# Making an expert's slot list as the first work of the expert two ahead of it, and passing over empty slots in the gather

## The diff under test

The list's matmuls move to the front of an expert's work on TensorE, and the sum to just behind the one-hot on VectorE. The turning of the gathered rows waits for one list more. The token numbers are made with an offset of -4096 that the sum adds back, so that a slot without a token holds row 4096; the gather has a bound of 511 and passes over rows beyond it.

```diff
+NOTOK = 4096
...
-            it(tokc[:, :, 1:2], [[P, TT], [0, 1]], 0, 0).then_inc(s.consts.sem, 1)
+            it(tokc[:, :, 1:2], [[P, TT], [0, 1]], -NOTOK, 0).then_inc(s.consts.sem, 1)
...
         def list_dve(dve, s, pair, p):
             dve.wait_ge(*s.tok_mm.at(2 * pair + p + 1))
             after(dve, s.xg_in[p], 16 * pair)
-            nc.vector.tensor_scalar(tok[:, p, :], bank[7][:, 0:1], bank[7][:, 1:2], None, ALU.add).then_inc(s.tok_made.sem, 1)
+            nc.vector.tensor_scalar(tok[:, p, :], bank[7][:, 0:1], bank[7][:, 1:2], float(NOTOK), ALU.add, ALU.add).then_inc(s.tok_made.sem, 1)
...
             pool.indirect_dma_start(out=xg[:, p, :], out_offset=None, in_=s.u[:, :],
-                                    in_offset=bass.IndirectOffsetOnAxis(ap=tok[:, p, :], axis=0)
+                                    in_offset=bass.IndirectOffsetOnAxis(ap=tok[:, p, :], axis=0),
+                                    bounds_check=SEQ - 1, oob_is_err=False
                                     ).then_inc(s.xg_in[p].sem, 16)
...
-        def rows_pe(pe, s, pair, p):
+        def rows_pe(pe, s, pair, p, next_listed):
...
-            pe.wait_ge(*s.tok_made.at(2 * pair + p + 1))
+            pe.wait_ge(*s.tok_made.at(2 * pair + p + 1 + next_listed))
...
         def expert_pe(pe, s, pair, p, last=False):
             e, q = 2 * pair + p, 1 - p
+            more = not (isinstance(pair, int) and pair == PAIRS - 1)
+            if more:
+                list_pe(pe, s, pair + 1, p)
             gate_up(pe, s, pair, p, 0, p, 2)
             if not last:
-                rows_pe(pe, s, pair + p, q)
+                rows_pe(pe, s, pair + p, q, more)
...
                 gate_up(pe, s, pair, p, 2, q, 0)
-            if not (isinstance(pair, int) and pair == PAIRS - 1):
-                list_pe(pe, s, pair + 1, p)
             pe.wait_ge(*s.h_made.at(e + 1))
...
                 one_hot(dve, s, pair + 1, p)
+                list_dve(dve, s, pair + 1, p)
...
-            if not (isinstance(pair, int) and pair == PAIRS - 1):
-                list_dve(dve, s, pair + 1, p)
...
-            rows_pe(pe, s, 0, 0)
+            rows_pe(pe, s, 0, 0, True)
```

## What the kernel has to compute

```python
SEQ, D_MODEL, N_EXPERTS, TOP_K, D_FF_EXPERT = 512, 1024, 16, 2, 512

def grouped_moe(u, router_w, router_bias, w_gu, w_down):
    tok = u.reshape(-1, D)
    aff = jax.nn.softmax((tok @ router_w).astype(f32), axis=-1)
    ...                      # best group of 4 experts, then the top 2 in it: comb (tokens x experts)
    out = jnp.zeros_like(tok)
    for e in range(N_EXPERTS):
        gate, up = jnp.split(tok @ w_gu[e], 2, axis=-1)
        out = out + comb[:, e:e + 1] * ((jax.nn.silu(gate) * up) @ w_down[e])
    return out.reshape(B, S, D)
```

## The kernel as it stood

| | before |
|---|---|
| median of 3 runs | 1640.94 us (1638.69 to 1645.2) |
| profiled execution's own time | 1636.06 us |
| its span | 1634.3 us |
| TensorE matmul busy | 1293.1 us (79%) |
| VectorE busy | 1111.3 us (68%) |
| ScalarE busy | 761.9 us (47%) |
| mean DMA rate | 218 GB/s |
| indirect gathers of xg (L875) | 32, 4.1 to 9.3 us to landing |
| one-hot (L854) | 32, 684 ns each |

### One profiled run, no edit

One profiled execution on the slowest core, in us unless ns is written; L12 is line 12 of the kernel. 1 busy time (PEld: TensorE's weight loads), 2 busy tenths in 40 slices (PEclk: granted clock), 3 DMA queues, 4 the chain that ended last, 5 costly groups with the idle time before them and its releaser, 6 DMA issues. The chain is left out here.

```text
span 1634.3 us, 18079 instructions
## 1 busy us (share of the span) xinstructions
PE 1293.1 (79%) x6537; PEld 1025.4 (63%) x6537; DVE 1111.3 (68%) x1210; ACT 761.9 (47%) x836; POOL 188.4 (12%) x257
## 2 busy tenths in 40 slices
PE   1499968349999999339768999999933999999950
PEld 0377747137777777238766788887822777777730
DVE  5568665648889888475644556555375699898846
ACT  0223212217777777423322444446121677777732
POOL 2011110200000000120000112111030000000012
PEclk9899989569999999659957999999965999999975
DMA  8467763229999999722401222231421799999942
GB/s 304 186 233 243 247 228 118 92 79 351 380 364 389 388 392 389 274 77 80 131 5 52 91 78 91 81 120 41 161 98 69 271 381 393 390 394 387 396 180 87
DMA packets 107407, 356.01 MB, mean 218 GB/s; under 512 B 7746, under 2 KB 16062, under 8 KB 107342
## 3 DMA queue, kind: packets, MB, share of 16 engines
q1 hardware_dynamic: 82920, 268.47, 43.7%
q0 software_dynamic: 19568, 69.78, 12.3%
q10 hardware_dynamic: 4854, 16.88, 2.5%
HBM read 329.89 MB, written 25.21 MB: 217 GB/s over the span
## 5 line engine op out<-in xcount | busy, mean ns | idle before, releaser
L945 DVE TENSOR_TENSOR w_lo<-raw,w_hi 128x2048 fp32r<-128x2048 f32 x189 | 433.4, 2298 | 86.9 <-ACT w_hi L939 86.8
L939 ACT ACTIVATE w_hi<-raw 128x2048 fp32r<-128x2048 f32 x189 | 362.4, 1918 | 89.5 <-PE bank L205 74.5
L203 PE MATMUL bank<-w_lo,xe_hi 128*128 128x512 f32 x512 | 212.8, 416 | 7.6 <-DVE xe_lo L902 7.3
L204 PE MATMUL bank<-w_hi,xe_lo 128*128 128x512 f32 x512 | 204.6, 400 | 0.0
L205 PE MATMUL bank<-w_hi,xe_hi 128*128 128x512 f32 x512 | 204.3, 399 | 0.0
L198 DVE TENSOR_TENSOR w_lo<-raw,w_hi 128x2048 fp32r<-128x2048 f32 x37 | 84.9, 2300 | 150.1 <-ACT w_hi L193 149.6
L193 ACT ACTIVATE w_hi<-raw 128x2048 fp32r<-128x2048 f32 x37 | 70.4, 1908 | 155.0 <-PE bank L205 154.3
L203 PE MATMUL bank<-u_lo,w_hi 128*128 128x512 f32 x320 | 134.1, 419 | 7.0 <-DVE q L1619 3.6
L205 PE MATMUL bank<-u_hi,w_hi 128*128 128x512 f32 x320 | 128.9, 403 | 0.0
L204 PE MATMUL bank<-u_hi,w_lo 128*128 128x512 f32 x320 | 128.8, 403 | 0.0
L318 DVE SCALAR_TENSOR_TENSOR acc<-ada,silu_c,acc 128x1024 f32<-128x1024 f32 x88 | 112.4, 1277 | 12.4 <-DMA ada<-in_ada_w_dram 7.7
(11 more groups left out here) (255 smaller groups left out, 2439.1 us busy)
## 6 DMA issues: line engine op xcount, KB each, us to landing
raw<-in_w_gu_dram SPq DMA_DIRECT2D x128, 1024.0 KB, 7.9
raw<-in_w_down_dram SPq DMA_DIRECT2D x64, 1024.0 KB, 8.3
ada<-in_ada_w_dram POOLq DMA_DIRECT2D x64, 512.0 KB, 5.6
scratch_y<-ye ACTq DMA_DIRECT2D x32, 512.0 KB, 7.4
ada<-in_ada_w_dram SPq DMA_DIRECT2D x32, 512.0 KB, 3.7
raw<-in_conv_w_in_dram SPq DMA_DIRECT2D x12, 1024.0 KB, 10.2
rows<-scratch_mods POOLq DMA_DIRECT2D x12, 512.0 KB, 5.0
raw<-in_w_kv_dram SPq DMA_DIRECT2D x6, 1024.0 KB, 9.1
```

The costliest lines, as they stand in the source:

```text
L203: nc.tensor.matmul(o, lh, rl, start=start, stop=False)
L204: nc.tensor.matmul(o, ll, rh, start=False, stop=False)
L939: nc.scalar.activation(w_hi[:, hslot, :], raw[:, slot, :], ACT.Copy).then_inc(hi_done, 1)
L945: nc.vector.tensor_tensor(w_lo[:, slot, :], raw[:, slot, :], w_hi[:, hslot, :].bitcast(F32), ALU.subtract).then_inc(lo_done, 1)
```

## On the chip

Slower: a run takes 12.4% more time than it did.

With the change the kernel takes 1844.09 us (median of 4 runs, 1838.87 to 1844.71) against 1639.82 us before, taken beside it: a ratio of 1.1244, 95% interval 1.1191 to 1.1298. It is 12.4% slower, 204 us.

The account below looks back on a forecast made before the run. The prediction took TensorE to bound the expert loop. From 1641 us it added 154 for stalls and 45 for the fallen clock, and took off 2 for earlier gathers: 1838 us, range 1785 to 1870.

Parts of the forecast that it names:

- TensorE sets the pace of the expert loop: In the expert loop TensorE is busy 19.82 of 20 us, so fewer gathered bytes buy almost nothing.
- the rival that the DMA sets the pace: Expert loop: fewer bytes save 0.6 us in each of 32 experts, ending at 1621 us; faster by over 0.5%: chance 0.03.
- The one-hot cannot be early: Between experts, VectorE makes it only after its last subtraction, following ScalarE's copy, which begins when TensorE finishes the expert before.
- The stall: At an expert's start TensorE stands still some 5.5 us for the one-hot; 28 stalls, 154 us.
- The clock: Behind each gap TensorE runs 3 to 4 us at half clock, losing 1.5 to 2 us; about 45 us over 28 experts.
- The give-back of 2 us: At a layer's first gather, the earlier list and passed-over rows give back a few us, entered as 2 in the sum.

## Afterwards

### Why the prediction was right

The main cause: with the list in front of an expert's first block, TensorE stands still at the start of 28 experts until VectorE has made the one-hot. Its wait for the one-hot grew by 139 us, and the granted clock, which falls in each of these gaps, cost about 57 us more. With the one-hot made one expert earlier and the list left in front, the kernel took 1639.78 us, against 1844.09 us with the change and 1638.02 us for the kernel before beside that run.

- TensorE sets the pace of the expert loop, so a stall of TensorE is paid in full and saved gather bytes are worth nothing: right. With 8.4 MB fewer gathered and no stall the ratio to the kernel before was 1.0015 (0.9991 to 1.0039); the rival that the DMA sets the pace had asked for 1621 us.
- The one-hot cannot be early, because it stands on VectorE behind a subtraction that waits for ScalarE's copy into a w_hi buffer which TensorE frees only with the last block of the expert before: right, and each step of that chain is seen in the trace after the change (copy 1.91, subtraction 2.29, one-hot 0.68 us).
- The stall, forecast as 5.5 us in each of 28 experts and 154 us in all: a little too large. TensorE's wait for the one-hot rose from 12.0 to 150.9 us, 139 us or 4.96 us an expert. The forecast had put 0.35 us down for hand-overs between engines, and the trace of one expert leaves 0.04 us for them (4.92 us from TensorE's last matmul to the list, of which copy, subtraction and one-hot are 4.88). It had also counted the list's own 0.25 us as lost, which TensorE spent before as well, in another place. With the gap filled with matmuls whose result nobody uses, so that the clock stayed up and only the stall was left, the kernel was 146 us slower than before; the interval of that ratio, 1.0846 to 1.0943, is 139 to 154 us.
- The clock, forecast as 3 to 4 us at half clock and 1.5 to 2 us lost in each expert, 45 us in all: right in kind, a little too small. In all 28 experts the granted clock fell to 0.50 in the gap, and it was back at 1.00 only 3.0 to 6.1 us after the list's matmuls began, 4.8 us on average. The first block behind the gap took 4.92 us on average in place of 2.88, which is 2.0 us an expert and 57 us in all; filling the gap gave back 53 us (against the moved list alone) to 60 us (against the whole change). The Trainium skill describes the same pattern in "TensorE: Matmul & The Clock Gate", under "HAM oscillation — how this bites in real kernels": a kernel whose every tile begins at half clock because it waited for data ahead of each. The trace here agrees, with 0.50 behind a gap of 4.93 us.
- The give-back of 2 us where the first gather of a layer is waited for: about 1 us. TensorE's wait for gathered rows was 10.7 us before and 9.8 us after.

Stall and clock together are 139 + 57 = 196 us of the 204 measured; the other 8 us are not assigned, and the interval of the ratio, 1.1191 to 1.1298, is 17 us wide. The mechanism was forecast and came out. That 1838 us lay so near to 1844 is in part luck: the two errors of size, 15 us too much and 12 us too little, go opposite ways.

One step was not foreseen: that the bound by itself costs. With the bound and the list in its old place the kernel was 1.1% slower (1657.03 us), since the gather then came too late: TensorE waited for gathered rows 19 times, 30.5 us, in place of 3 times and 10.7 us. In the change itself this does not show, because the list is early and the gather lands long before its rows are turned.

### What to carry to other kernels

Before a piece of work is moved to the front of the engine that sets the pace, follow its input back to what frees it: if that chain runs through the same engine's last instruction of the round before, the move turns hidden work into a wait of the whole chain. Here the move cost nothing once the producer was moved by a round as well (1639.78 us for 1638.02). And look at the granted clock behind a gap that comes back in every round: here each gap of 5 us let it fall to half, which cost 2 us more.

### What was not expected of the hardware

A gather with a bound that passes over half its rows can be slower for the kernel than one that reads them all: 1657.03 us for 1638.02 with the list in its old place. With the bound GpSimd started it 0.77 us after the sum that makes its list, without the bound 0.27 us after it, in all 28 gathers of the expert loop of each run here. The late start then met a weight subtraction. With the bound alone all 28 gathers of the expert loop started 0.4 to 0.85 us into a subtraction and took 2.30 to 2.76 us; in the changed kernel, where VectorE is idle at that moment, they took 0.98 to 0.99 us.

The spans of GpSimd are rough, but their ends are regular. With the bound alone each of the 28 gathers ended 0.86 to 0.87 us after the end of the subtraction that was running, and so did all 26 that started inside a subtraction in the kernel with the earlier one-hot. The bound is not needed for it: in the kernel before, without a bound, the two gathers that started some 0.36 us into a subtraction took 2.74 us and ended 0.81 us after it, while 25 others, started within 0.02 us of a subtraction's start, took 0.93 to 0.94 us. So the gather's part behaves as if it had waited for the subtraction's end, and what the bound adds is the 0.5 us that brings its start inside one. The Trainium skill, in "SBUF — State Buffer", section "Who interferes with whom", says that a VectorE instruction with two inputs in SBUF contends with a GpSimd instruction that reads SBUF, and that the order in which the two are issued decides which is blocked. The subtraction has two such inputs and the gather's list lies in SBUF, so the trace agrees, with 2.64 us for 0.94. The same section infers that such a subtraction does not hold up a DMA's descriptors, which need the write interface; if that holds, it is another part of the gather that waits. That this contention is the cause was not tried by itself.

A row that is passed over does not vanish from the queue: the software queue has 19568 packets with and without the bound, but with it 8.38 MB less in them, and the packets of the whole kernel under 512 B rose by 2048 (7746 to 9794), 64 for each of 32 gathers.
